# Feed-forward pairs of a two-layer block: high and low token parts as one operand of 512 columns in four of seven products, with GpSimd in the gate path

**Profile.** The page is one execution under the profiler, slowest core; times in us unless marked ns, Lnnn a source line. Parts: engine busy times, 40 slices in busy tenths (PEclk is TensorE's granted clock), DMA queues, the critical chain, the costliest instruction groups (busy, mean ns, idle before and its releaser), DMA issues.

```text
span 1513.3 us, 23600 instructions
## 1 busy us (share of the span) xinstructions
PE 1497.9 (99%) x9156; PEld 1343.9 (89%) x9156; DVE 1071.1 (71%) x1279; ACT 744.2 (49%) x1102; POOL 54.2 (4%) x101
## 2 busy tenths in 40 slices
PE   8999999999999999999999999999999999999998
PEld 7899998889988889899999888788888888889997
DVE  5888885326856847888886665788888865736873
ACT  6545443226566427544444234567676633344554
POOL 1000000001200002000000000100000000000001
PEclk9999999999999999999999999999999999999999
DMA  6233323232232222233335663222223132322331
GB/s 198 84 112 101 96 81 140 89 105 84 69 103 84 82 101 69 87 109 93 102 111 195 236 208 84 57 65 74 57 82 83 56 111 84 112 85 87 107 112 56
DMA packets 135044, 153.33 MB, mean 101 GB/s; under 512 B 3728, under 2 KB 123660, under 8 KB 134972
## 3 DMA queue, kind: packets, MB, share of 16 engines
q1 hardware_dynamic: 131712, 137.38, 28.9%
q0 software_dynamic: 3024, 14.88, 2.9%
q10 hardware_dynamic: 236, 0.06, 0.0%
HBM read 150.08 MB, written 2.23 MB: 101 GB/s over the span
## 4 chain that ended last, share of the span: by engine, by line
PE 96%; DVE 2%; ACT 1%; issue 0%; DMA 0%; DVEq 0%; ACTq 0%
PE ps L2532 20%; PE ps L2697 20%; PE ps L2534 19%; PE ps L2533 19%; PE ps L2702 10%; PE ps L2897 1%; PE ps L3003 1%; PE ps L3013 1%; PE ps L2983 1%; PE ps L2982 1%; PE ps L3012 1%; PE ps L2615 0%; PE ps L2964 0%; PE ps L2675 0%; DVE wl L1544 0%
## 5 line engine op out<-in xcount | busy, mean ns | idle before, releaser
L2532 PE MATMUL ps<-ah,wh 128*128 128x512 f32 (+1 forms) x1136 | 431.7, 380 | 3.8 <-DVE wl L1945 1.4
L2534 PE MATMUL ps<-ah,wl 128*128 128x512 f32 (+1 forms) x1136 | 425.6, 375 | 0.0
L2533 PE MATMUL ps<-al,wh 128*128 128x512 f32 (+1 forms) x1136 | 425.2, 374 | 0.0
L1544 DVE TENSOR_TENSOR wl<-raw,wh 128x2048 fp32r<-128x2048 f32 x59 | 135.2, 2291 | 191.2 <-ACT wh L831 191.0
L2532 PEld LDWEIGHTS ps<-ah,wh 128*128 128x128 f32 x1136 | 213.9, 188 | 43.3 <-issue 2.3
L2534 PEld LDWEIGHTS ps<-ah,wl 128*128 128x128 f32 x1136 | 213.8, 188 | 38.9
L2533 PEld LDWEIGHTS ps<-al,wh 128*128 128x128 f32 x1136 | 214.1, 188 | 35.5
L831 ACT ACTIVATE wh<-raw 128x2048 fp32r<-128x2048 f32 x60 | 114.7, 1911 | 236.7 <-PE ps L2534 233.0
L2697 PE MATMUL ps<-al,wh 128*128 128x256 f32 x704 | 172.7, 283 | 0.0
L2697 PE MATMUL ps<-ah,wh 128*128 128x256 f32 x704 | 172.7, 283 | 0.0
L2697 PEld LDWEIGHTS ps<-al,wh 128*128 128x128 f32 x704 | 135.2, 192 | 0.1
(11 more groups left out here) (436 smaller groups left out, 2535.6 us busy)
## 6 DMA issues: line engine op xcount, KB each, us to landing
raw<-in_w_ffn_in SPq DMA_DIRECT2D x74, 512.0 KB, 3.6
raw<-in_w_in SPq DMA_DIRECT2D x52, 512.0 KB, 4.4
raw<-in_w_ffn_out SPq DMA_DIRECT2D x22, 1024.0 KB, 5.0
ada_raw<-in_w_ada POOLq DMA_DIRECT2D x8, 1536.0 KB, 7.2
raw<-in_w_mix_in SPq DMA_DIRECT2D x10, 1024.0 KB, 5.4
raw<-in_w_ffn_in SPq DMA_DIRECT2D x7, 1024.0 KB, 5.3
raw<-in_w_in SPq DMA_DIRECT2D x6, 1024.0 KB, 5.6
raw<-in_w_mix_out SPq DMA_DIRECT2D x4, 1024.0 KB, 5.0
```

The source lines that it names most:

```text
L1544: nc.vector.tensor_tensor(wl[n % 2][:], raw[n % 2][:], wh[n % 2][:].bitcast(fp32), ALU.subtract).then_inc(lo_done, 2 if n + 1 in AHEAD else 1)
L2532: nc.tensor.matmul(bank, w[0], m[0], start=start, stop=False, skip_group_check=shared)
L2533: nc.tensor.matmul(bank, w[0], m[1], start=False, stop=False, skip_group_check=shared)
L2534: return nc.tensor.matmul(bank, w[1], m[0], start=False, stop=stop, skip_group_check=shared)
```

**Old kernel.**

| What | us |
|---|---|
| median of 3 runs (lowest, highest) | 1515.03 (1514.87, 1515.17) |
| the profiled execution | 1514.94 |
| its span in the profile | 1513.3 |

**Reference program.**

```python
def swiglu(x, w_in, w_out):                      # x: 512 tokens x 1024, w_in: 1024 x 5632, w_out: 2816 x 1024
    gate, up = jnp.split(x @ w_in, 2, axis=-1)
    return (jax.nn.silu(gate) * up) @ w_out

def first_block(x, ...):
    h = swiglu(rmsnorm(x, norm_ffn1_pre), w_ffn1_in, w_ffn1_out)
    x = x + 0.5 * rmsnorm(h, norm_ffn1_post)
    h = mixer(rmsnorm(x, norm_mix_pre), ...)
    x = x + rmsnorm(h, norm_mix_post)
    h = swiglu(rmsnorm(x, norm_ffn2_pre), w_ffn2_in, w_ffn2_out)
    return x + 0.5 * rmsnorm(h, norm_ffn2_post)
# a second block (attention, pooling, branches, a gated sum) follows
```

**Patch.** In the products B11, T2, T3 and T4 of both feed-forward stages (not in the gated stage of the second block, which uses the same function) the high and the low activations are kept in one tile, `both`, and a new function `sided` moves them as one operand of 512 columns: 8 matmuls of 512 columns replace the 16 of 256, and the 8 matmuls with `wl` stay. High and low results land side by side in a bank, so such a product takes two banks (0 and 1, or 6 and 7, by the parity of the pair) and has a high side and a low side which have to be added later.

ACT copies the high side and the low side of `up1` and `gate1` (two copies for one), and the low side of the last sum into `whole2`. GpSimd adds the copied low side to `up1` and to `gate1` and takes over both scalings of the gates. DVE joins `gate2` in two steps (high side, then low side) and adds the high side to `whole2` before the last multiplication. The order of the output product's banks changes with the banks.

```diff
+        up1_side, gate1_side = (tile[:].rearrange("p (c t) -> p c t", c=2) for tile in (acc, h7))
...
+        def high_side(par):
+            return ps[:, SIDE * par:SIDE * par + 2, 0:T // 2]
+        def low_side(par):
+            return ps[:, SIDE * par:SIDE * par + 2, T // 2:T]
...
+            def sides(f):
+                r_half = [rstd[:, COLS[h]].unsqueeze(1).to_broadcast([P, 2, T // 2]) for h in range(2)]
+                first = SEVEN_AT[f]
+                def added(i, n, step, tile, side):
+                    pool.wait_ge(copied, i * 6 + (3 * n + step))
+                    nc.gpsimd.tensor_tensor(tile[:], tile[:], side, ALU.add).then_inc(side_added, 1)
+                def scaled(i, n, h, tile):
+                    pool.wait_ge(joined, i * 6 + (3 * n + h + 1))
+                    nc.gpsimd.tensor_tensor(tile[:], tile[:], r_half[h], ALU.mult).then_inc(gate_ready, 1)
+                def pair(i, par):
+                    n = first + par
+                    added(i, n, 1, up1, up1_side)
+                    added(i, n, 3, gate1, gate1_side)
+                    scaled(i, n, 0, gate1)
+                    scaled(i, n, 1, gate2)
...
+                def last_side(i, par):
+                    act.wait_ge(hid_ready, i * 2 + (f * NFO + PLAIN[f] + par))
+                    nc.scalar.activation(whole2[:], low_side(par % 2), ACT.Copy).then_inc(side_copied, 1)
...
+                    def sided_product(target, side):
+                        nc.scalar.activation(target[:], high_side(par % 2), ACT.Copy)
+                        nc.scalar.activation(side, low_side(par % 2), ACT.Copy).then_inc(copied, 1)
...
                     else:
                         used(0)
+                        last_side(i, par - 1)
...
-                    product(up1, BANK1[par % 2])
+                    sided_product(up1, up1_side)
...
-                    product(gate1, BANK1[par % 2])
+                    sided_product(gate1, gate1_side)
...
-                        nc.vector.tensor_tensor(at, ps[:, BANK1[par % 2], :].rearrange("p (c t) -> p c t", c=2), at, ALU.mult).then_inc(hid_ready, 1)
+                        dve.wait_ge(side_copied, i * 2 + (n + 1))
+                        nc.vector.tensor_tensor(whole2[:], high_side(par % 2), whole2[:], ALU.add).then_inc(last_joined, 1)
+                        dve.wait_ge(last_joined, i * 2 + (n + 1))
+                        nc.vector.tensor_tensor(at, whole2[:], at, ALU.mult).then_inc(hid_ready, 1)
...
-                    def scaled(tile, h):
-                        dve.wait_ge(joined, i * 6 + (3 * n + h + 1))
-                        nc.vector.tensor_tensor(tile[:], tile[:], r_half[h], ALU.mult).then_inc(gate_ready, 1)
+                    def sided_join(tile):
+                        nc.vector.tensor_tensor(tile[:], high_side(par % 2), tile[:], ALU.add).then_inc(high_joined, 1)
+                        dve.wait_ge(high_joined, i * 2 + (n + 1))
+                        nc.vector.tensor_tensor(tile[:], low_side(par % 2), tile[:], ALU.add).then_inc(joined, 1)
...
                     dve.wait_ge(copied, i * 6 + (3 * n + 3))
+                    dve.wait_ge(side_added, i * 4 + (2 * n + 2))
                     join(gate1, BANK5)
                     if not end:
                         weight_sum("T2", i, n + 1)
-                    scaled(gate1, 0)
...
-                    join(gate2, BANK1[par % 2])
+                    sided_join(gate2)
                     if not end:
                         low(0, i, n + 1)
-                    scaled(gate2, 1)
...
+            def sided(f, i, n, k, par):
+                moving = both_of(f, PRODUCTS[k])
+                for nb in range(2):
+                    for kk in range(KD // 2):
+                        nc.tensor.matmul(ps[:, SIDE * par + nb, :].rearrange("p (s t) -> p s t", s=2), ring_of(wh, f, k)[:, kk, nb * P:(nb + 1) * P],
+                                         moving[:, :, kk, :], start=k == 0 and kk == 0, stop=False, skip_group_check=True)
+                pe.wait_ge(p_lo, i * 2 * PRODS + (PRODS * n + k + 1))
+                for nb in range(2):
+                    for kk in range(KD // 2):
+                        last = nc.tensor.matmul(ps[:, SIDE * par + nb, 0:T // 2], ring_of(wl, f, k)[:, kk, nb * P:(nb + 1) * P], moving[:, 0, kk, :],
+                                                start=False, stop=kk == KD // 2 - 1, skip_group_check=True)
+                last.then_inc(p_used, 1)
...
+                    if f < 2 and name in ("B11", "T2", "T3", "T4"):
+                        sided(f, i, n, k, par)
+                        continue
...
-                unit(0, first=True, blocks=[6, 7, 2, 3, BANK1[SEVEN[f] % 2], BANK5, BANK2, BANK1[1 - SEVEN[f] % 2]], before=free)
+                earlier, later = SIDE * (SEVEN[f] % 2), SIDE * (1 - SEVEN[f] % 2)
+                unit(0, first=True, blocks=[2, 3, earlier, earlier + 1, BANK5, BANK2, later, later + 1], before=free)
```

More of the change, by code:

```diff
@@ L115 @@
 BANK1, BANK2, BANK5 = (0, 1), 4, 5
+SIDE = 6
 BRANCH_BANK = (4, 2, 0, 2, 0, 2, 0, 2)
@@ L169, in program @@
         xT = sb("xT", [P, KD, T])
-        ah = sb("ah", [P, KD, T], f32r)
-        al = sb("al", [P, KD, T], f32r)
+        both = sb("both", [P, 2, KD, T], f32r)
+        ah, al = both[:, 0], both[:, 1]
         raw = [sb(f"raw{i}", [P, SLOT]) for i in range(2)]
@@ L212, in program @@
                 xl = sb("xl", [P, SLOT], f32r, where=inner)
-            sh = sb("sh", [P, 3, KD // 2, T // 2], f32r, where=phase)
-            sl = sb("sl", [P, 3, KD // 2, T // 2], f32r, where=phase)
+            both_sums = sb("both_sums", [P, 2, 3, KD // 2, T // 2], f32r, where=phase)
+            sh, sl = both_sums[:, 0], both_sums[:, 1]
             t4 = sb("t4", [P, KD // 2, CB], where=phase)
             ada = sb("ada", [P, 3 * D], where=phase)
+            whole2 = sb("whole2", [P, 2, T // 2], where=phase)
         with ExitStack() as phase:
@@ L334, in program @@
         copied, joined, gate_ready, gate_silu, half_done = sem("copied"), sem("joined"), sem("gate_ready"), sem("gate_silu"), sem("half_done")
+        side_copied, side_added, high_joined, last_joined = sem("side_copied"), sem("side_added"), sem("high_joined"), sem("last_joined")
         rhi_done, rlo_done = sem("rhi_done"), sem("rlo_done")
@@ L543, in weight_of, with both_of @@
             return raw_of(f, name)
+        def high_side(par):
+            return ps[:, SIDE * par:SIDE * par + 2, 0:T // 2]
+        def low_side(par):
+            return ps[:, SIDE * par:SIDE * par + 2, T // 2:T]
+        def both_of(f, name):
+            if name == "T3":
+                return both_sums[:, :, 1, :, :]
+            low, high = slice(0, KD // 2), slice(KD // 2, KD)
+            return both[:, :, high if name == "T4" else low, COLS[name != "B11"]]
         def moving_of(f, name):
@@ L760, in ada_load @@
                 pool.dma_start(ada_raw[:, b, :, :], WAD[:, 4 * b:4 * b + 4, bass.ds(i * ADA, ADA)]).then_inc(ada_in[b], 16)
+            def sides(f):
[13 more added lines that the diff above has]
+                    scaled(i, n, 1, gate2)
+                pool.wait_ge(gt_done, PLAIN_AT[f] + PLAIN[f])
+                pair(0, 0)
+                pair(0, 1)
+                with pool.Fori(1, SEVEN[f] // 2) as i:
+                    pair(i, 0)
+                    pair(i, 1)
+                if SEVEN[f] % 2:
+                    pair(SEVEN[f] // 2, 0)
+            sides(0)
             pool.wait_ge(rlo_done, 2)
@@ L781, in _ @@
             add_residual(3)
+            sides(1)
             pool.wait_ge(p_used, PRODS * (SEVEN[0] + SEVEN[1]))
@@ L1017, in product @@
                     def product(target, bank):
-                        nc.scalar.activation(target[:], ps[:, bank, :].rearrange("p (c t) -> p c t", c=2), ACT.Copy).then_inc(copied, 1)
+                        nc.scalar.activation(target[:], by_pair(ps[:, bank, :]), ACT.Copy).then_inc(copied, 1)
+                    def sided_product(target, side):
+                        nc.scalar.activation(target[:], high_side(par % 2), ACT.Copy)
+                        nc.scalar.activation(side, low_side(par % 2), ACT.Copy).then_inc(copied, 1)
                     def gate(h):
@@ L1083, in ffn @@
                 act.wait_ge(p_used, PRODS * (last + 1))
+                last_side((SEVEN[f] - 1) // 2, (SEVEN[f] - 1) % 2)
                 hi(base_out + 1)
@@ L1736, in ffn @@
                 r2 = rstd[:].unsqueeze(1).to_broadcast([P, 2, T])
-                r_half = [rstd[:, COLS[h]].unsqueeze(1).to_broadcast([P, 2, T // 2]) for h in range(2)]
                 def unit(j, i=0):
@@ L1824, in join @@
                     def join(tile, bank):
-                        nc.vector.tensor_tensor(tile[:], ps[:, bank, :].rearrange("p (c t) -> p c t", c=2), tile[:], ALU.add).then_inc(joined, 1)
-                    def scaled(tile, h):
-                        dve.wait_ge(joined, i * 6 + (3 * n + h + 1))
```

(13 more changed lines are left out.)

**Forecast.** TensorE was taken to bound the kernel before, a VectorE-GpSimd-ScalarE loop after. A stage of 19.74 + 8 x 20.3 + 1.5 = 183.6 against 181.43, twice, added 4.4 to 1515.03: 1519.4 us, range 1507.5 to 1527.

**Effect.** Change in run time: +0.43%.

The changed kernel takes 1521.58 us (median of 6 runs, 1521.51 to 1521.73) against 1515.02 (6 runs, 1514.87 to 1515.17): 1.0043 times the time, 95% interval 1.003 to 1.0056, so 6.56 us slower. The span of the profiled execution went from 1513.3 to 1519.9.

What follows compares the result with a forecast made beforehand.

Steps and rivals of the forecast that it cites:

- A ring through three engines: In each pair, VectorE waits on ScalarE, ScalarE on GpSimd, GpSimd on VectorE: 20.3 us, above TensorE's 19.74.
- the holds: GpSimd's two additions a pair delay VectorE instructions with two SBUF operands: 0.6 and 1.04, together 1.65 us.
- join(gate1) to low(0), 4.63: From VectorE's gate1 join through GpSimd's scaling, ScalarE's Silu and high(0) to the next pair's low(0): 4.63 us.
- low(0) to join(gate1), 15.65: VectorE's rest of the pair, from low(0) to the next gate1 join: 14.0 us of slots and waits, plus 1.65 of the holds.
- The wait of that multiplication on the whole2 addition: VectorE's second multiplication waits for the addition just ahead: 0.11 us extra, 0.72 from start to start.
- A gap of about 0.5 ahead of T4: TensorE stands idle about 0.5 us in most pairs before product T4, waiting for VectorE's second join of gate2.
- 1.5 at the end of a stage: TensorE's output product waits 1.5 us for the low half of its weights, a wait that wasn't there before.
- 0.2268 per wide matmul, 0.42 saved a pair: On TensorE, a 512-column matmul takes 0.2268 against 0.2400 for two of 256, making the pair 19.74 us.
- the first pair: Each stage's opening pair has no earlier multiplication in front of it and was counted at 19.74 us.
- TensorE stays the bound: Rival: VectorE's loop stays under 19.74 us a pair, the holds under 1.1; about 1508 us, chance 0.28.
- the wide matmuls that save nothing: Rival: TensorE's pair stays at 20.16 us; 1520 us, its chance included in the forecast's 0.42.
- Longer holds: Rival: GpSimd slower (1.69 its own) or each delay of VectorE a full 1.25 us; 1526 us, chance 0.20.

Runs made afterwards that it cites:

- high_first: Changed kernel with ScalarE making high(0) and high(1) of the next pair, or the output weight halves, ahead of the Silus of gate1 and gate2; 1510.53 us.
- joins_first: Kernel high_first with VectorE's two joins of gate2 moved ahead of the T2 sum of the next pair; 1514.21 us.
- scales_on_dve: Changed kernel with the two gate scalings moved from GpSimd back to VectorE, GpSimd keeping the two additions; 1541.76 us.
- spare_read: Changed kernel with one more GpSimd product a pair, reading rstd twice into an unused tile, behind gate1's addition; 1535.70 us.

**Why the prediction was right, and where it was off.**

1. *A ring through three engines becomes the bound:* right. Predicted 20.3 a pair, measured 20.45 in the first stage and 20.34 in the second (the same ScalarE line, 658.86 to 821.58, over 8). Shown from three sides: without the holds 1510.7, with the ring broken 1510.5, with a hold added 1535.7.
2. *join(gate1) to low(0), 4.63:* 160.31 - 155.59 = 4.72. The hand-over from GpSimd to Silu took 0.14 (158.56 to 158.70) in place of 0.03.
3. *low(0) to join(gate1), 15.65:* 176.06 - 160.31 = 15.75. The holds were where predicted: 0.54 for 0.6 at the second multiplication, and 2.31 - 1.21 = 1.10 for 1.04 at the sum T1. The wait of that multiplication on the whole2 addition was undersized: 146.53 - 145.70 = 0.83 from start to start, where 0.72 was counted.
4. *A gap of about 0.5 ahead of T4:* the trace counts 0.40 idle at most, 5.4 us in 15 pairs; from the last matmul's slot (157.34 + 8 x 0.12 = 158.30) to T4's start it is 0.56.
5. *1.5 at the end of a stage:* 1.37.
6. *0.2268 per wide matmul, 0.42 saved a pair:* too good. Eight take 143.12 - 141.28 = 1.84, 0.230 each, and the narrow ones keep (146.00 - 144.08) / 16 = 0.120; 104 x 0.120 + 32 x 0.230 = 19.84, and 19.81 is what the kernels bound by TensorE show. The saving is some 0.35 a pair. I took the pace from another stretch, in which wide matmuls stand behind wide ones. In this kernel it mattered only in the first pair. In the rival "TensorE stays the bound" it is 18 x 0.07 = 1.3 of the 2.5 us between 1508 and the 1510.5 that high_first measured; the rest is VectorE's pair of 19.88 and the ends of the stages, where the last pair takes 20.17.

The mechanism was right and the sum too small, +4.4 for +6.56. By terms: pairs 8 x 0.15 + 8 x 0.04 = 1.5; what is left of a stage, the first pair and the edges, 20.1 (185.09 - 8 x 20.45 - 1.37) and 20.0 (184.04 - 8 x 20.34 - 1.37) in place of 19.74, 0.6; the end waits -0.3. That is 4.4 + 1.8 = 6.2, and 0.3 lies outside the stages. Why the second stage's pairs are 0.1 shorter wasn't tried. Its trace shows where: TensorE doesn't wait ahead of T4 in the first two pairs, and the second multiplication takes 1.16 (at 683.75) in place of 1.23.

Of the rivals, the wide matmuls that save nothing fall by the pairs of 19.81 (20.16 before). Longer holds fall by 0.54 and 1.10, and GpSimd's 2.33 is 1.10 of waiting until VectorE's next slot (151.12 to 152.22) and 1.23 of its own, as the earlier trace rows was read.

**What to carry to other kernels.**

When an instruction moves to another engine, list what stands behind its consumer in each in-order queue, and close the ring: here the next pair's weight copy stood behind Silu, and putting it ahead on ScalarE gave 11 us back (1521.58 to 1510.53) with every hold still there. Look for every such ring, not the first alone; the second one cost two experiments 20 us. Price GpSimd's help by the VectorE instructions with two SBUF operands that it will hold, and take a matmul's pace from the stretch in which it will run.

**What was unexpected of the hardware.**

- A wide matmul takes 0.230 where it follows narrow ones, in the pairs and right behind them in the output product (245.44, 245.67, 245.90), but 0.227 at 261.64 to 265.95 and in the first product of each stage (eight of them 1.82, 60.01 to 61.83), which follow wide ones. No run tells why.
- TensorE's granted clock fell to 0.50 behind two waits: in joins_first behind 1.86 (above), and in scales_on_dve from 251.85 to 255.20, behind 1.75 ahead of the last T4 of the first stage, whose last pair took 23.39 where that of the second took 22.53. Behind the wait of 1.48 at the second stage's end of joins_first, the 1.37 of the changed kernel, and another 1.75 of scales_on_dve at the same place of its second stage, it stayed at 1.00, so the length of a wait alone does not tell.
- The hold by a GpSimd product of a tile with itself was 0.85, where sums of two tiles held 1.04 to 1.13. GpSimd's own time was shorter by as much: from the start of the held instruction to GpSimd's end it is 0.98 in spare_read (157.79 to 158.77), and 1.23 at the addition to gate1 (152.22 to 153.45).
- A wait on VectorE's own last result cost 0.23 behind the whole2 addition (0.83 from start to start, 0.60 for a slot of that size) in the pairs of the loop, but 0.12 in a pair written out (227.59 to 228.31, 0.72), and 0.11 elsewhere (1.25 for 1.14). At that line the trace has register operations of 57 to 65 ns on VectorE's sequencer, 12 for its 18 instructions; that they are the extra tenth is an inference that no run tested.
